# First mixer of a hybrid encoder: the query and key/value products as three products of split operands

### What is the reference?

```python
def mla_mixer(h, cos, sin, w_in, g_qa, w_qb, g_kva, w_kvb, g_q, g_k, w_o):
    b, s, _ = h.shape                                   # 1, 256
    z = h @ w_in
    c_q, c_kv, k_rope = jnp.split(z, [512, 1024], axis=-1)
    q = (rms_norm(c_q, g_qa) @ w_qb).reshape(b, s, 16, 192)        # 512 -> 16 heads x 192
    kv = (rms_norm(c_kv, g_kva) @ w_kvb).reshape(b, s, 16, 256)    # 512 -> 16 heads x 256
    k_nope, v = jnp.split(kv, [128], axis=-1)
    ...
    q = rms_norm(q, g_q)
    k = rms_norm(k, g_k)
    ...
    o = blocked_attention(q, k, v, 1.0 / math.sqrt(192), chunk_causal=True)
    return o.reshape(b, s, 16 * 128) @ w_o
```

### Which lines change?

The weights of each group are split in place: ScalarE rounds them into the other half-rows of the buffer (`mla_high`), and GpSimd overwrites the weights with the rests (`mla_low`). The transposed latents are kept as a rounded part, made by the copy out of PSUM that was there before, and a rest, which VectorE subtracts from PSUM. `mla_products` makes three float32r products per chunk in place of one in float32. In the loop, the key/value weights of the next group are rounded between the two sets of copies of transposed queries and keys, and the query weights of the group after next in the third attention step. The release of the key/value half stands ahead of the transposes, and the four key/value pieces follow the second to fifth attention step in place of the first to fourth. Ahead of the loop, the first two tiles are rounded among the latent steps and the second query tile between the query and key/value copies. Some declarations are left out of the diff.

```diff
@@ -203,7 +203,8 @@
         raw_v = area(NB * TILE, b=NB)
         qn = area(NB * TILE, b=NB)
         kn = area(NB * TILE, b=NB)
-        gate = area(NB * TILE, b=NB)
+        low_place = taken[0]
+        taken[0] += RC * T
         qT = area(4 * T, h=4)
         kT = area(4 * T, h=4)
         qropeT = area(T)
@@ -214,13 +215,20 @@
         og = area(2 * P, r=2)
         tmp_a = area(NB * 2 * ROPE, b=NB, h=2)
         tmp_b = area(NB * 2 * ROPE, b=NB, h=2)
-        cqT = area(RC * T, c=RC)
-        ckvT = area(RC * T, c=RC)
+        latent_high = [parts_over(f"latent_high{t}", room_at + 4 * (taken[0] + t * RC * T), [RC, T]) for t in range(2)]
+        taken[0] += 2 * RC * T
         rope_w = area(KC * ROPE, k=KC)
         rope_low = parts_over("rope_low", room_at + 4 * (taken[0] - KC * ROPE), [KC, ROPE])
         rope_high = parts_over("rope_high", room_at + 4 * taken[0], [KC, ROPE])
         taken[0] += KC * ROPE
+        latent_low = [parts_over(f"latent_low{t}", room_at + 4 * place, [RC, T])
+                      for t, place in enumerate((low_place, taken[0]))]
+        taken[0] += RC * T
         assert taken[0] <= 2 * RING * D
+
+
+        mla_high = [a[:, RC:2 * RC, :] for a in (w_low, w_high)]
+        mla_low = [a[:, 0:RC, :] for a in (w_low, w_high)]
 
         scores = share[:, 0:D]
         peer_qT = share[:, D:D + 2 * T].rearrange("p (c t) -> p c t", c=2)
...
@@ -692,6 +703,12 @@
             pool.tensor_tensor(rope_low[:, :, :], rope_w, rope_high[:, :, :], ALU.subtract).then_inc(rope_split2, 1)
             low_parts([S_IN], 1)
             low_parts([S_IN + 1])
+            with pool.Fori(0, mla.groups) as g:
+                for t, n in enumerate((2 * MLA_QK, 2 * (NOPE + VDIM))):
+                    half, number = mla.w(g, t)
+                    pool.wait_ge(mla_split[half], number + 1)
+                    pool.tensor_tensor(mla_low[half][:, :, 0:n], wbuf[:, half, 0:RC, 0:n], mla_high[half][:, :, 0:n],
+                                       ALU.subtract).then_inc(mla_rest[half], 1)
             low_parts_looped(S_O0, 4)
             slots = UNITS * SLOTS
             for n in range(LEAD):
@@ -795,6 +812,7 @@
                     if t:
 
                         pe.wait_ge(lat_done, b + 1)
+                        pe.wait_ge(lat_low, b + 1)
                     for c in range(RC):
                         last = transpose(sbank(b)[:, c * P:(c + 1) * P], (qn, kn)[t][:, b, c * P:(c + 1) * P])
                     last.then_inc(lat_full, 1)
@@ -884,12 +902,15 @@
 
                 def piece(b, ks):
                     if ks[0] == 0:
-                        pe.wait_ge(w_full[wh], 64 * (wn + 1))
+                        pe.wait_ge(mla_rest[wh], wn + 1)
 
                         pe.wait_ge(evac[gh], 2 * gn + b + 1)
+                    dst, rows = gbank(gh, b)[:, 0:n], slice(b * P, (b + 1) * P)
                     for k in ks:
-                        last = pe.matmul(gbank(gh, b)[:, 0:n], (cqT, ckvT)[t][:, k, b * P:(b + 1) * P],
-                                         wbuf[:, wh, k, 0:n], start=k == 0, stop=k == RC - 1)
+                        high, low = latent_high[t][:, k, rows], latent_low[t][:, k, rows]
+                        pe.matmul(dst, high, mla_high[wh][:, k, 0:n], start=k == 0, stop=False)
+                        pe.matmul(dst, high, mla_low[wh][:, k, 0:n], start=False, stop=False)
+                        last = pe.matmul(dst, low, mla_high[wh][:, k, 0:n], start=False, stop=k == RC - 1)
                     if ks[-1] == RC - 1:
                         last.then_inc(g_full[gh], 1)
 
@@ -906,17 +927,18 @@
                 for e in (mla.t_full, mla.s_full, mla.pt_full, mla.o_full):
                     e.credit(pe)
                 pe.wait_ge(lat_done, 2)
+                pe.wait_ge(lat_low, 2)
                 run(mla_products(0, 0))
                 pe.wait_ge(lat_done, 4)
+                pe.wait_ge(lat_low, 4)
                 kv = mla_products(0, 1)
                 run(kv[0:2])
                 release(0, 0)
                 run(kv[2:4])
                 with pe.Fori(0, mla.groups - 1) as g:
                     ahead = mla_products(g + 1, 0)
+                    release(g, 1)
                     qk_transposes(mla, g, 0, ahead)
-
-                    release(g, 1)
                     qk_transposes(mla, g, 1, ahead)
 
                     steps, kv = attention(mla, g), mla_products(g + 1, 1)
@@ -924,10 +946,11 @@
                         step()
                         if i == 0:
                             release(g + 1, 0)
-                        run(kv[i:i + 1])
+                        else:
+                            run(kv[i - 1:i])
+                release(mla.groups - 1, 1)
                 for kind in range(2):
                     qk_transposes(mla, mla.groups - 1, kind, [])
-                release(mla.groups - 1, 1)
                 run(attention(mla, mla.groups - 1))
 
             def out_projection(at):
@@ -1302,10 +1325,16 @@
                     act.wait_ge(lat_ss, t + 1)
                     square_root(l_root[:, 2 * t:2 * t + 2], l_sum[:, 2 * t:2 * t + 2], Q_RANK, lat_root)
 
+                def first_split(t):
+                    n = (2 * MLA_QK, 2 * (NOPE + VDIM))[t]
+                    act.wait_ge(w_full[t], 64)
+                    nc.scalar.activation(mla_high[t][:, :, 0:n], wbuf[:, t, 0:RC, 0:n],
+                                         ACT.Copy).then_inc(mla_split[t], 1)
+
                 def turned(t):
                     for b in range(NB):
                         act.wait_ge(lat_full, 2 * t + b + 1)
-                        nc.scalar.activation((cqT, ckvT)[t][:, :, b * P:(b + 1) * P],
+                        nc.scalar.activation(latent_high[t][:, :, b * P:(b + 1) * P],
                                              sbank(b)[:, 0:RC * P].rearrange("p (c t) -> p c t", c=RC),
                                              ACT.Copy).then_inc(lat_done, 1)
 
@@ -1316,7 +1345,9 @@
                 turned(0)
                 copied(1, raw_k)
                 root(1)
+                first_split(0)
                 turned(1)
+                first_split(1)
 
             def roots(at, g, kind):
                 at.ss_ready.done(act, g, kind)
@@ -1406,19 +1437,31 @@
                         copy_out(mla.g(g, 1), b, raw_k[:, b, :], TILE)
                     roots(mla, g, 1)
 
-                def both_transposed(g):
-                    for kind in range(2):
-                        transposed(mla, g, kind)
+                def split(g, t):
+
+                    half, number = mla.w(g, t)
+                    n = (2 * MLA_QK, 2 * (NOPE + VDIM))[t]
+                    act.wait_ge(w_full[half], 64 * (number + 1))
+                    nc.scalar.activation(mla_high[half][:, :, 0:n], wbuf[:, half, 0:RC, 0:n],
+                                         ACT.Copy).then_inc(mla_split[half], 1)
+
+                def group(g, last=False):
+                    transposed(mla, g, 0)
+                    split(g + 1, 1)
+                    transposed(mla, g, 1)
+                    copy_q(g + 1)
+                    attention(mla, g, lambda step: step == 2 and not last and split(g + 2, 0))
+                    copy_kv(g + 1)
 
                 copy_q(0)
+                split(1, 0)
                 copy_kv(0)
-                with act.Fori(0, mla.groups - 1) as g:
-                    both_transposed(g)
-                    copy_q(g + 1)
-                    attention(mla, g)
-                    copy_kv(g + 1)
-
-                both_transposed(mla.groups - 1)
+                with act.Fori(0, mla.groups - 2) as g:
+                    group(g)
+                group(mla.groups - 2, True)
+
+                for kind in range(2):
+                    transposed(mla, mla.groups - 1, kind)
                 attention(mla, mla.groups - 1, lambda step: step < 4 and high_parts(S_O0, qs=(step,)))
 
             def slot(n):
@@ -1775,6 +1818,11 @@
                         V.scalar_tensor_tensor(out=(qn, kn)[t][:, b, :], in0=raw[:, b, :],
                                                scalar=l_inv[:, 2 * t + b:2 * t + b + 1], in1=g[:, :],
                                                op0=ALU.mult, op1=ALU.mult).then_inc(lat_norm, 1)
+                    for b in range(NB):
+                        dve.wait_ge(lat_done, 2 * t + b + 1)
+                        V.tensor_tensor(latent_low[t][:, :, b * P:(b + 1) * P],
+                                        sbank(b)[:, 0:RC * P].rearrange("p (c t) -> p c t", c=RC),
+                                        latent_high[t][:, :, b * P:(b + 1) * P], ALU.subtract).then_inc(lat_low, 1)
 
             def head_norms(at, g, kind, part=None):
 
```

More of the change, by code:

```diff
@@ L340, in hybrid_encoder @@
         norm_root, norm_done = sem("norm_root"), sem("norm_done")
+        mla_split = [sem(f"mla_split{i}") for i in range(2)]
+        mla_rest = [sem(f"mla_rest{i}") for i in range(2)]
+        lat_low = sem("lat_low")
```

### What does the profiler show before the change?

The page is one execution under the profiler, slowest core; times in us unless marked ns, Lnnn a source line. Parts: engine busy times, 40 slices in busy tenths (PEclk is TensorE's granted clock), DMA queues, the critical chain, the costliest instruction groups (busy, mean ns, idle before and its releaser), DMA issues.

```text
span 3545.2 us, 26394 instructions
## 1 busy us (share of the span) xinstructions
PE 2820.3 (80%) x7244; PEld 1317.5 (37%) x7244; DVE 2047.7 (58%) x3580; ACT 944.1 (27%) x2342; POOL 1415.1 (40%) x1062
## 2 busy tenths in 40 slices
PE   7887777787876988888888688998988877676676
PEld 6445633343432433333333233443433322222222
DVE  4443266666667554555654655455565566777765
ACT  4444322222222223324221222332332122222221
POOL 4005455554655322222332432222233255555553
PEclk9997999998998999999989899999998988888888
DMA  5223699999999999999999999999999999999998
GB/s 167 71 74 131 231 416 416 415 408 420 415 417 421 417 417 417 417 417 418 414 419 418 413 418 417 418 417 417 416 403 417 418 409 418 417 420 415 415 415 357
DMA packets 246420, 1345.34 MB, mean 379 GB/s; under 512 B 27152, under 2 KB 48144, under 8 KB 113936
## 3 DMA queue, kind: packets, MB, share of 16 engines
q0 software_dynamic: 147456, 1073.81, 73.2%
q1 hardware_dynamic: 98832, 269.99, 20.0%
HBM read 1341.62 MB, written 2.10 MB: 379 GB/s over the span
## 4 chain that ended last, share of the span: by engine, by line
DMA 64%; PE 20%; issue 10%; DVE 3%; POOL 2%; ACT 1%; SPq 0%; DVEq 0%; POOLq 0%; ACTq 0%
DMA room<-in_peer_v_dram,index 64%; PE psum L1010 13%; PE psum L1061 3%; PE psum L751 1%; PE psum L752 1%; PE psum L753 1%; POOL room L675 1%; POOL w_low L659 1%; DMA wbuf<-in_mla_w_in_dram 1%; POOL room L685 0%; DVE resid L2003 0%; PE psum L949 0%; DVE room L1992 0%; PE psum L976 0%; PE psum L713 0%
## 5 line engine op out<-in xcount | busy, mean ns | idle before, releaser
L1010 PE MATMUL psum<-room,diag 128*128 128x512 f32 x3072 | 1626.7, 671 | 638.5 <-DMA room<-in_peer_v_dram,index 601.7
L1992 DVE CUSTOM_DVE_ANT_0 room<-room,normed 128x2048 f32<-128x2048 f32 x512 | 1172.6, 2290 | 671.1 <-DMA room<-in_peer_u_dram,index 665.9
L1010 PEld LDWEIGHTS psum<-room,diag 128*128 128x128 f32 x3072 | 605.3, 209 | 1594.8 <-issue 1302.3
L685 POOL DMA_INDIRECT room<-in_peer_v_dram,index x512 | 733.3, 1432 | 1073.0 <-PE psum L1010 1028.1
L675 POOL DMA_INDIRECT room<-in_peer_u_dram,index x512 | 567.3, 1108 | 763.2 <-DVE dots L1992 538.0
L1061 PE MATMUL psum<-wbuf,normedT 128*128 128x512 f32 x1536 | 694.8, 595 | 0.0
L1431 ACT ACTIVATE acts<-dots 128x1 f32<-128x1 f32 x512 | 103.6, 202 | 1829.1 <-DVE dots L1992 1828.6
L2003 DVE SCALAR_TENSOR_TENSOR resid<-room,acts,resid 128x512 f32<-128x512 f32 x512 | 384.4, 751 | 284.9 <-DMA room<-in_peer_v_dram,index 284.2
L1061 PEld LDWEIGHTS psum<-wbuf,normedT 128*128 128x128 f32 x1536 | 285.6, 191 | 330.8 <-issue 327.6
L1440 ACT ACTIVATE diag<-ident,acts 128x128 f32<-128x128 f32 x512 | 205.5, 401 | 48.5 <-ACT acts L1435 1.9
L659 POOL TENSOR_TENSOR w_low<-wbuf,w_high 128x2048 fp32r<-128x2048 f32 x23 | 105.4, 4592 | 258.7 <-ACT w_high L1280 258.7
(11 more groups left out here) (208 smaller groups left out, 1693.5 us busy)
## 6 DMA issues: line engine op xcount, KB each, us to landing
wbuf<-in_fox_w_in_dram SPq DMA_DIRECT2D x128, 1024.0 KB, 12.5
wbuf<-in_fox_w_o_dram SPq DMA_DIRECT2D x32, 1024.0 KB, 12.2
wbuf<-in_peer_w_q_dram SPq DMA_DIRECT2D x32, 1024.0 KB, 14.7
wbuf<-in_mla_w_o_dram SPq DMA_DIRECT2D x16, 1024.0 KB, 5.1
wbuf<-in_peer_w_q_dram SPq DMA_DIRECT2D x32, 512.0 KB, 9.2
wbuf<-in_mla_w_in_dram SPq DMA_DIRECT2D x8, 1024.0 KB, 6.6
wbuf<-in_mla_w_kvb_dram SPq DMA_DIRECT2D x32, 256.0 KB, 3.4
room<-in_peer_u_dram,index POOLq DMA_INDIRECT x512, 17.4
```

Source lines behind the costliest of these rows:

```text
L685: pool.indirect_dma_start(v_ring[:, r, :], None, v_table, bass.IndirectOffsetOnAxis(index[:, number % 2, s:s + 1], 0)).then_inc(v_full[r], 16)
L1010: mm = pe.matmul(psum[:, q, :], diag[:, r, :], v_ring[:, r, q * TILE:(q + 1) * TILE], start=at == 0, stop=at == WINDOW - 1, skip_group_che ...
L1992: V.tensor_tensor_reduce(u_ring[:, r, :], u_ring[:, r, :], normed[:, b, :], 1.0, 0.0, ALU.mult, ALU.add, dots[:, r:r + 1]).then_inc(dot_do ...
```

### What were the times without the change?

| | |
|---|---|
| the three runs | 3545.14, 3547.59, 3548.01 us (median 3547.59) |
| span of the profiled execution | 3545.2 us |
| mean granted TensorE clock over the span | 0.928 of full speed |
| busy over the span | PE 80%, DVE 58%, POOL 40%, ACT 27% |
| chain that ended last | DMA 64%, PE 20%, issue 10% |
| loop of the first mixer | about 99 to 283 us from the start of the span |
| busy from 160 to 180 us | PE 16.73, DVE 10.65, ACT 8.01, POOL 0.00 of 20 us |

### What happened to the run time?

The kernel now needs 0.87% more time.

The kernel with the change takes 3576.25 us (median of five runs, 3576.15 to 3581.12) against 3547.59 us (3545.14 to 3549.48): 28.7 us more. The ratio is 1.0087, 95% interval 1.0076 to 1.0097. It is slower by 0.9%, inside the range forecast, and 9 us above the forecast point.

A forecast was written before the change was run, and what follows sets the result against it. The first mixer, a serial chain, was taken to pass changes to the end one for one. Six turns make 14 us, key sums come about 7 us later, less some 2 us for shorter pieces: +19 us, 3567 us, range 3553 to 3584.

The forecast's parts named there:

- The serial mixer: First mixer: a serial chain overlapping nothing that follows, so its gains or losses reach the end one for one.
- The fourth scaling: VectorE's scaling of the fourth block's probabilities, each turn: ends at about 170.5 instead of 169.31, 1.2 us later.
- The last piece ahead of the last values: End of a turn: the last key/value piece now runs ahead of the last values, about 1.1 us more.
- the stretch ahead of the loop: Before the loop: key sums, done at 99.77 us in the kernel before, come about 7 us later.
- the load and the roots behind it in ScalarE's queue: Before the loop: second query tile's rounding waits for buffer and load, roots behind it; within the 7 us.
- The way to the other side: Turns shorten by their full 2.4 us, subtractions hide: seven turns give back 17 us, 3531 us; faster had chance 0.09.
- they only fill TensorE's waits: Inside a turn: products fill TensorE's waits, so much of the 2 to 2.5 us saved lies in waits.

### Why was the forecast right, and where its sum was wrong?

The forecast was 3567 us, 3553 to 3584, and slower with a chance of 0.85; 3576.25 was measured, 28.7 us above the kernel before. A turn (one group of two heads in the loop) took 29.12 us in place of 25.76. A rest is what GpSimd subtracts: the part of a weight that rounding leaves.

**The main cause.** The rests of the split weights are made by GpSimd in 3.4 to 4.5 us a tile, and in neither order of the products that was run is that hidden. With the subtractions in the loop cut to 32 columns and the key/value pieces back in their old places, the kernel took 3550.98 us in place of 3576.25, and a turn 25.21 us: the loss of the loop was gone. The subtractions cost a turn in two ways:

- The key/value rest is ready 3.4 us behind the first logits, so the change runs the key/value pieces a step later. That order alone, put into the float32 kernel without any splitting, made 3572.15 us of 3547.43. 1.43 us of a turn are the last piece, which then stands ahead of the last product with the values (with that piece alone moved: 3558.72 us against 3546.77). 2.04 us are the empty first step, in which TensorE idles 1.97 us, and behind which it ran at a granted clock of 0.60 in place of 1.00. In the changed kernel, where the pieces are shorter, the late order goes with 2.5 us a turn: 27.71 us with only the query subtraction cut, 25.21 us with the key/value subtraction cut too and the old order.
- The query subtraction holds up VectorE's scaling of the fourth block: 1.98 us in place of 0.35. Cutting that subtraction alone took 1.4 us from a turn and made 3571.83 us.

So a turn of the change is 25.76 − 0.55 for shorter products + 2.5 + 1.4 = 29.1 us; the three terms are differences of the same four turns, so that they add up says nothing more. In the step worth 2.5 us the key/value subtraction and the order changed together; that the subtraction itself held nothing in the late order is read from the trace alone, where the first transposes come 4.13 us behind the first logits, as before.

**The serial mixer.** The forecast said that gains and losses of the first mixer reach the end one for one. Right to a few us: 30.4 us at the start of the output projection, 28.7 us in the time, 34.1 us between the two traced spans.

**The fourth scaling.** Forecast as 1.2 us a turn, by reading off the kernel before that a scaling that meets a subtraction ends with it. Right: 1.98 us for 0.35, and 1.4 us a turn.

**The last piece ahead of the last values.** Forecast as 1.1 us. Right: the stretch with that piece grew by 1.00 us in the change, and the piece was worth 1.43 us in float32, where it is longer.

**Where the sum failed.** +19 us was forecast and +28.7 measured. The missing term is the empty first step. The forecast priced the piece where it was put and not where it was taken away: it gave no price to TensorE's idling in the first softmax, nor to the clock there. In the change the stretch behind that softmax took 3.84 to 4.12 us in place of 2.61 in each of the first six turns, at a granted clock of 0.50 to 0.56 in place of 1.00: 1.2 to 1.5 us a turn even with a shorter piece in it. That the empty step alone brings the clock down is shown in float32, where the logits ahead of it ran at 1.00. In the change it shares the fall: in two of the six turns the clock had gone down in the logits already, behind a wait of 1.48 us where it had been 0.81.

The other mis-sized term is the stretch ahead of the loop: the forecast put the first sums of key squares 7 us later, and they came 12.0 us later, the loop 10.8. The forecast had the load and the roots behind it in ScalarE's queue, but neither that the first products would wait for a subtraction nor that VectorE's first normalisation would meet one (3.44 us for 0.42). With the three subtractions there cut, the loop began 6.8 us sooner and the kernel took 3570.95 us. So what the forecast named is at most the other 4.0 us, and that its 7 came as near as it did is in part luck. The range held because it was wide enough for both.

**The way to the other side.** If the shorter products had come through whole, 2.4 us a turn, the time would have been 3531 us. With the subtractions cut and the old order, they are worth 0.55 us a turn. The forecast's reason was that they only fill TensorE's waits. That is most of it as far as is known, but there the granted clock, 0.93 over five turns in place of 0.96, takes a part that no run measured.

### What carries over to other kernels?

Filling work is work put where an engine would wait. Price a piece of it at both ends: where it is put, and where it is missing, with the clock that TensorE is granted around the new wait. A split of operands that must be made anew in every turn needs a place for the rounding and the subtraction off the chain; look for one with the duration of the whole subtraction in hand (here 3.4 to 4.5 us), and check each VectorE operation between two SBUF tiles that falls into it. When the order looks like a mistake, undo it alone first: here the key/value pieces put back alone made 3589.11 us, 13 us worse than the change.

### What did the runs show of the hardware?

A `tensor_tensor` of VectorE with both inputs in SBUF stood in GpSimd's subtraction too, not only the `tensor_scalar` that the kernel before had shown: 3.44 us in place of 0.42. The Trainium skill, "SBUF — State Buffer", section "Who interferes with whom", states that as well, for a VectorE operation with two SBUF inputs against a GpSimd operation that reads SBUF. The mask pass, which reads PSUM and the mask, did not wait: 0.29 us in the middle of the 4.50 us subtraction of its turn, in this timeline of after.

```profile
202.87 4.50 POOL L710 TENSOR_TENSOR w_high<-wbuf,w_high 128x2048 fp32r<-128x2048 f32 x1 [13.12 <-ACT w_high L1445]
...
205.17 0.29 DVE L1895 CUSTOM_DVE_ANT_0 room<-psum,mask_mla 128x128 f32<-128x128 f32 x1 [4.13 <-PE psum L862]
```

TensorE's clock fell in or behind waits of 1 to 2 us. In the float32 kernel with the pieces late, the logits ran at 1.00, TensorE waited 1.97 us, and the stretch behind had 0.60. In the turn of the change whose logits begin at 203.98 us it fell in these logits, about 1 us behind a wait of 1.48 us, and stayed at 0.50 through the next wait (1.07 us) and up to 211.6 us. In that time, split products of 512 columns follow each other every 0.43 us, against 0.23 us elsewhere: the two levels, 1.2 and 2.4 GHz.
